# First two projection steps cut into quarters and put between the modulation units of a two-branch mixer layer on eight cores

## The chip, the cores and the metric

The kernel runs on all 8 cores of one Trainium2 chip, each with its own part of the tokens. The metric is the device time of the slowest core in microseconds (us). The cores don't exchange data: each recomputes what it needs of the other cores' tokens.

## What is computed

One layer of a diffusion backbone for 128 context and 2048 latent tokens of width 1024. A conditioning vector gives shift, scale and gate (`mod`). The tokens are normalised, modulated, and go through one wide input projection; a bidirectional matrix-memory branch and a gated MLP branch read its parts.

```python
def mixer_layer(x, mod, C0, n0, m0, n_chunks, norm_g, w_in, b_if, g_sgu, w_s, b_s, w_proj_a, w_proj_b, w_out):
    shift, scale, gate = jnp.split(mod, 3, axis=-1)
    h = rmsnorm(x, norm_g) * (1 + scale[:, None]) + shift[:, None]
    q, k, v, o, z_a, g_if, u, v_b, z_b, g_a, g_b = split_cols(h @ w_in)
    ...
    y_a = jax.nn.sigmoid(o) * h_a * jax.nn.silu(z_a)
    y_b = u * spatial_gate(v_b, g_sgu, w_s, b_s, n_chunks) * jax.nn.silu(z_b)
    merged = jax.nn.sigmoid(g_a) * (y_a @ w_proj_a) + jax.nn.sigmoid(g_b) * (y_b @ w_proj_b)
    return x + gate[:, None] * (merged @ w_out), Cn, nn_, mn
...
        mod_ctx = jax.nn.silu(c_ctx)[None] @ w_ada[l] + b_ada[l]
        mod_lat = jax.nn.silu(c) @ w_ada[l] + b_ada[l]
```

## The kernel before

Each core owns 272 tokens (16 context, 256 latent) and also builds keys and values for the 14 remote chunks of 128 latent tokens. The products are cut into **steps** (`make_steps`, L58): 4 steps `q`, then 24 steps `o`, `z`, `u`, `zb`, `ga`, `gb`, then `kv` and the rest. A projection step makes two output tiles of 128 features for the 272 own tokens. It reads two **weight units** of 128 x 1024 f32 (512 KiB), each with half of the 1024 input features. Each value is held as a high and a low part in fp32r, so one product takes three matmuls (`PASSES`: low weight, low token, high-high); a projection step is 48 matmuls. ScalarE makes the high part of a unit and VectorE the low part (`split` on both engines, L659 and L1219). Steps write `blk[0]` and `blk[1]` in turn; step `s` waits until step `s-2` has been read out (`block_read`).

The units go through a ring of six places. SyncE issues their loads in order (`load`, L474), and a load into a used place waits for `w_used`, which counts finished units on TensorE. The same queue carries the modulation weights, the remote tokens (`load_x`) and the spills.

Before the first projection step stands the **modulation**: 16 units of `w_mod` (m0 to m15), four for each of four feature pairs. TensorE multiplies a unit by the conditioning columns (`mod_products`, L844), in `blk[1]`. After the four units of pair j, VectorE copies the sums (`take_rows`, L1264), TensorE turns rows into columns (`turn_rows`, L929), VectorE adds biases (`make_mod`, L1270 and L1272) and applies scale and shift to the own tokens (`modulate_pair`, L1284), ScalarE makes their high part (`high_pair`, L686), and VectorE the low part (`low_pair`, L1291), which raises `pair_ready`. Pair j is the input features 2j and 2j+1 of every projection product, counted in tiles of 128.

All engines work through lists that are written out by hand; an engine that waits holds up all that stands behind it on its list. Before the change TensorE does all 16 units, then step 0 (`first_products`, L854) with the last turn after its first input tile, and from step 1 on the loop over `STEPS` (`block_products`, L921 for these kinds). Behind the first step a second table sets the **norms of the remote tokens**: `STEP_OF[u]` is the step at which the squares of pair of chunks u are summed on TensorE; squaring, roots, scaling, modulation and the splits of these tokens hang on it at fixed distances.

Of the kernel before, what the change touches and what calls it, by code (L numbers as in the profile page):

```python
# [16 lines left out]
KT = D // P  # L17
H = 4
DH = D // H
# [12 lines left out]
NU = 2 + REM // 2  # L32
# [24 lines left out]
def make_steps():  # L57
    steps, unit = [], 0  # L58
    order = [("q", j) for j in range(4)]
    order += [(k, j) for j in range(4) for k in ("o", "z")] + [(k, j) for j in range(4) for k in ("u", "zb")]  # L60
    order += [(k, j) for k in ("ga", "gb") for j in range(4)] + [("kv", h) for h in range(H)]
    order += [(k, j) for k in ("vb", "kT", "v") for j in range(4)]
    order += [("pb", 0), ("pb", 1), ("gate", 0), ("pb", 2), ("gate", 1), ("pb", 3)]
    order += [(k, j) for k in ("pa", "out") for j in range(4)]
    for kind, j in order:
        n = 4 if kind in ("gate", "kv") else 2
        units = list(range(unit, unit + n))
        unit += n
        for g in range(REM // 2 if kind == "kv" else 1):
            steps.append(Step(kind, j, g, units, len(steps)))  # L70
    return steps, unit
# [60 lines left out]
def build(nc):  # L132
# [34 lines left out]
    with top:  # L167
# [230 lines left out]


        SQUARED_AT, SUMS_AT, ROOTS_AT, SCALED_AT, MODULATED_AT, HIGH_AT, LOW_AT, GATES_AT = ({s: [] for s in range(-1, len(STEPS))} for _ in range(8))  # L400
        STEP_OF = [0, 1] + [3 + (u - 2) * 9 // 4 for u in range(2, NU)]
        for u in range(1, NU):
            SQUARED_AT[STEP_OF[u] - 1].append(u)
            SUMS_AT[STEP_OF[u]].append(u)
            ROOTS_AT[STEP_OF[u] + 1].append(u)
            SCALED_AT[STEP_OF[u] + 2].append(u)

# [18 lines left out]


        X_AT = {i: [] for i in range(len(STEPS))}
        for u in range(3, NU):
            for k in range(2):  # L430
                X_AT[STEP_OF[u] - 4 + k].append((u, k))

        def ahead(s):

            if s.i < FIRST["kv"]:
                return [2 * s.i + 3, 2 * s.i + 4]
            if s.i == FIRST["kv"]:
                return [s.units[-1]]
            return next_units(s)
# [28 lines left out]
        with nc.Block() as block:  # L468

            @block.sync  # L470
            def _(sp):
# [20 lines left out]
                load_mod(0)  # L492
                load_mod(1)
                sp.dma_start(wif, w_if).then_inc(wif_loaded, 16)
                load_mod(2)
                load(0)
                load_mod(3)
                load(1)
                load(2)
                sp.dma_start(x1, x_ctx).then_inc(x_loaded[1], 16)  # L500
                load(3)
                sp.dma_start(cst[:, N_FIRST:], consts[:, N_FIRST:]).then_inc(more_const_loaded, 16)
                load_x(2, 0)
                load_x(2, 1)
                load(4)
                load(5)
                sp.wait_ge(m_used, MOD_UNITS)
                for i in range(FIRST["kv"]):
                    load(RING + 2 * i)
                    if i:  # L510
                        spill(STEPS[i - 1])
                    if RING + 2 * i + 1 < KV_UNITS + RING - 1:
                        load(RING + 2 * i + 1)
                    for u, k in X_AT[i]:
                        load_x(u, k)
                spill(STEPS[FIRST["kv"] - 1])
# [139 lines left out]
            def _(act):  # L656
# [110 lines left out]
                act.wait_ge(wif_loaded, 16)  # L767
                nc.scalar.activation(few_if[0], wif, ACT.Copy).then_inc(wif_hi, 1)
                high_pair(0)
                high_pair(1)  # L770
                split(0)
                high_pair(2)
                split(1)
                high_pair(3)
                split(2)
                for s in STEPS:
                    i = s.i
                    if i:
# [37 lines left out]
            def _(pe):  # L816
# [18 lines left out]
                def mod_products(m):  # L835

                    j, uu = m // PER_PAIR, m % PER_PAIR
                    pe.wait_ge(m_loaded[m], 16)
                    if uu == 0 and j >= 2:
                        pe.wait_ge(rows_taken, j - 1)  # L840
                    half, cols = uu % 2, slice((uu // 2) * DH, (uu // 2 + 1) * DH)
                    for k in range(4):
                        q = 32 * k
                        last = nc.tensor.matmul(blk[1][q:q + 32, j % 2, cols], csil[:, 4 * half + k, :], w_mod_at(m)[:, k * DH:(k + 1) * DH],  # L844
                                                start=(half == 0), stop=(half == 1), tile_position=(0, q))
                    last.then_inc(m_used, 1)

# [9 lines left out]

                def block_products(s, between):
                    b = blk[s.p]
                    if s.i >= 2:  # L860
                        pe.wait_ge(*block_read(STEPS[s.i - 2]))
                    if s.kind == "gate":
                        for uu, n in enumerate(s.units):
                            pe.wait_ge(w_split, n + 1)
# [238 lines left out]
                mod_products(4)  # L1103
                turn_rows(0)
                spread(0)
                for m in range(5, 9):
                    mod_products(m)
                turn_rows(1)
                for m in range(9, 13):
                    mod_products(m)  # L1110
                turn_rows(2)
                for m in range(13, MOD_UNITS):
                    mod_products(m)
                q0 = STEPS[0]
                pe.wait_ge(w_split, 1)
                pe.wait_ge(pair_ready, 1)
                first_products(q0, 0)
                turn_rows(3)
                for K in range(1, KT):
                    if K % 2 == 0:  # L1120
                        pe.wait_ge(pair_ready, K // 2 + 1)
                    if K == 4:
                        last.then_inc(w_used, 1)
                        pe.wait_ge(w_split, 2)
                    last = first_products(q0, K)
                last.then_inc(w_used, 1)

                for s in STEPS:
                    i = s.i
                    if i == 2:  # L1130
                        pe.wait_ge(more_const_loaded, 16)
                    if i:
                        block_products(s, SCALED_AT[i])
                    for u in SUMS_AT[i]:
                        sum_squares(u)
# [60 lines left out]
            def _(dve):  # L1196
# [62 lines left out]
                def take_rows(j):  # L1259

                    dve.wait_ge(m_used, PER_PAIR * (j + 1))
                    if j >= 2:
                        dve.wait_ge(mod_turned, j - 1)
                    nc.vector.tensor_copy(mod_rows[:, j % 2, :], blk[1][:, j % 2, :]).then_inc(rows_taken, 1)  # L1264

                def make_mod(j):

# [372 lines left out]
                take_rows(1)  # L1640
                low_pair(0)
                make_mod(1)
                modulate_pair(1)
                dve.wait_ge(wif_hi, 1)
                nc.vector.tensor_tensor(few_if[1], wif, few_if[0].bitcast(F32), ALU.subtract).then_inc(wif_split, 1)
                low_pair(1)
                take_rows(2)
                split(0)
                make_mod(2)
                modulate_pair(2)  # L1650
                low_pair(2)
                take_rows(3)
                make_mod(3)
                modulate_pair(3)
                split(1)
                low_pair(3)
                split(2)
                for s in STEPS:
                    i = s.i
                    if i:  # L1660
# [209 lines left out]
```

## Time and profile before

| what | value |
|---|---|
| median of 3 runs | 843.11 us (842.21 to 843.41) |
| the profiled execution: its own time | 843.68 us |
| its span on the slowest core (core 2) | 842.1 us |
| spans of the 8 cores | 838.4 to 842.1 us |
| TensorE busy | 811.6 us, 96% of the span |
| VectorE / ScalarE / GpSimd busy | 407.6 / 276.2 / 76.2 us |
| data moved | 107.32 MB, mean 127 GB/s |

The profile is of one execution, on its slowest core. The 1.6 us by which the execution's time exceeds the span lie around the program. A busy share over the whole span says little here: the first 48 us, in which the modulation weights arrive, differ from the rest, where TensorE hardly pauses. So the views to read are those with time in them: the chain of work that ended last, the timeline of an engine, and the table of stretches with the clock that TensorE was granted (1.00 is 2.4 GHz, 0.50 is 1.2 GHz).

### The profile page before, as it was taken

The numbers are of one execution on the slowest core, as the hardware profiler recorded it, in microseconds if no ns is written. First come the engines' busy times: TensorE is split into PE (matmuls) and PEld (weight loads), VectorE is DVE, ScalarE is ACT, GpSimd is POOL, SyncE is SP. The second block draws the span as 40 slices with busy tenths as digits, with TensorE's granted clock in tenths as the row PEclk, the third lists the DMA queues.
The fourth block names the chain that finished last, engine by engine and source line by source line (L and its number), as shares of the span: only waits on it lengthen the run. The fifth ranks groups of instructions, "written<-read, shape, count | busy, mean of one in ns | idle before, by whom it ended". The sixth has DMA issues, their size and how long they took to land.

```text
span 842.1 us, 13180 instructions; the slowest of 8 cores (838.4 to 842.1 us)
## 1 busy us (share of the span) xinstructions
PE 811.6 (96%) x5054; PEld 732.8 (87%) x5054; DVE 407.6 (48%) x686; ACT 276.2 (33%) x403; POOL 76.2 (9%) x77
## 2 busy tenths in 40 slices
PE   3799999999999999999999999999999999999995
PEld 1499999999998888888888888888999999988994
DVE  2566979967342215312422232322533557577763
ACT  1256777675331103111310130111334332235240
POOL 1024533300000000000000000000100000000011
PEclk9789999999999999999999999999999999999997
DMA  8999867646660003100310030002395542356641
GB/s 252 330 272 281 245 220 221 190 141 191 168 187 1 1 0 101 51 1 1 101 51 0 1 100 26 1 0 73 114 310 171 182 128 82 123 172 225 201 131 53
DMA packets 30445, 107.32 MB, mean 127 GB/s; under 512 B 3612, under 2 KB 3868, under 8 KB 29616
## 3 DMA queue, kind: packets, MB, share of 16 engines
q1 hardware_dynamic: 26784, 90.44, 34.8%
q0 software_dynamic: 3312, 14.78, 5.2%
q10 hardware_dynamic: 288, 1.26, 0.7%
q8 instruction: 41, 0.67, 0.3%
q14 instruction: 20, 0.16, 0.1%
HBM read 97.15 MB, written 9.32 MB: 126 GB/s over the span
## 4 chain that ended last, share of the span: by engine, by line
PE 89%; DMA 4%; DVE 3%; SPq 2%; issue 1%; ACT 1%; POOLq 0%; DVEq 0%; ACTq 0%; POOL 0%
PE blk L882 37%; PE blk L921 29%; PE blk L898 8%; PE side L997 5%; DMA mod_b<-w_mod 2%; PE side L970 2%; SPq L479 1%; PE side L1037 1%; PE blk L854 1%; PE side L1035 1%; DMA hrem_raw<-x_rem 1%; PE side L1016 1%; DMA wlo_raw<-w_units 1%; PE side L1057 1%; ACT whi L659 1%
## 5 line engine op out<-in xcount | busy, mean ns | idle before, releaser
L882 PE MATMUL blk<-whi,hrem 128*128 128x512 f32 x896 | 283.1, 392 | 0.0
L882 PEld LDWEIGHTS blk<-whi,hrem 128*128 128x128 f32 x896 | 168.3, 188 | 36.2
L1219 DVE TENSOR_TENSOR wlo<-wlo_raw,whi 128x1024 fp32r<-128x1024 f32 x119 | 151.6, 1295 | 86.3 <-ACT whi L659 84.4
L882 PE MATMUL blk<-wlo,hrem 128*128 128x512 f32 x448 | 174.9, 390 | 0.0
L921 PE MATMUL blk<-hown,whi 128*128 128x272 f32 (+1 forms) x848 | 170.0, 296 | 0.0
L659 ACT ACTIVATE whi<-wlo_raw 128x1024 fp32r<-128x1024 f32 x119 | 122.1, 1051 | 79.4 <-DMA wlo_raw<-w_units 79.4
L921 PEld LDWEIGHTS blk<-hown,whi 128*128 128x128 f32 x848 | 136.5, 188 | 0.2
L1315 DVE SCALAR_TENSOR_TENSOR kslot<-blk,ew,kslot 128x256 fp32r<-128x256 f32 x56 | 27.0, 483 | 216.0 <-ACT vslot L710 216.0
L921 PE MATMUL blk<-hown,wlo 128*128 128x272 f32 (+1 forms) x424 | 127.6, 301 | 0.6 <-DVE stage L1310 0.6
L708 ACT ACTIVATE kslot<-blk,ew 128x256 fp32r<-128x256 f32 x56 | 26.6, 475 | 257.2 <-PE blk L882 242.0
L882 PEld LDWEIGHTS blk<-wlo,hrem 128*128 128x128 f32 x448 | 84.2, 188 | 17.1
L921 PEld LDWEIGHTS blk<-hown,wlo 128*128 128x128 f32 x424 | 79.8, 188 | 1.0 <-issue 0.7
L898 PE MATMUL blk<-whi,hown 128*128 128x256 f32 x384 | 69.9, 282 | 0.0
L898 PEld LDWEIGHTS blk<-whi,hown 128*128 128x128 f32 x384 | 59.4, 188 | 0.1
L898 PE MATMUL blk<-wlo,hown 128*128 128x256 f32 x192 | 54.0, 281 | 0.0
L997 PEld LDWEIGHTS side<-vslot,kslot 128*128 128x128 f32 x336 | 44.1, 190 | 2.3
L997 PE MATMUL side<-vslot,kslot 128*128 128x258 f32 x336 | 44.7, 282 | 0.0
L544 POOL TENSOR_TENSOR hrem_raw<-hrem_raw 128x1024 f32<-128x1024 f32 (+2 forms) x21 | 39.3, 1872 | 15.9 <-ACT hrem_raw L664 13.5
L898 PEld LDWEIGHTS blk<-wlo,hown 128*128 128x128 f32 x192 | 36.1, 188 | 0.0
L580 POOL DMA_DIRECT2D state_d<-run_state x4 | 2.2, 539 | 344.2 <-DVE run_state L1374 344.2
L921 PE MATMUL blk<-hown,whi_end 128*128 128x272 f32 x144 | 27.6, 289 | 0.0
L699 ACT ACTIVATE stage<-blk 128x544 f32<-128x544 f32 x20 | 12.4, 622 | 40.0 <-PE blk L921 40.0
(267 smaller groups left out, 1006.3 us busy)
## 6 DMA issues: line engine op xcount, KB each, us to landing
wlo_raw<-w_units SPq DMA_DIRECT2D x119, 512.0 KB, 4.4
hrem_raw<-x_rem SPq DMA_DIRECT2D x14, 512.0 KB, 7.5
mod_a<-w_mod SPq DMA_DIRECT2D x12, 512.0 KB, 15.2
own_d<-stage SPq DMA_DIRECT2D x20, 272.0 KB, 4.8
wlo_end_raw<-w_units SPq DMA_DIRECT2D x9, 512.0 KB, 4.4
run_state<-state POOLq DMA_DIRECT2D x4, 514.0 KB, 5.2
state_d<-run_state POOLq DMA_DIRECT2D x4, 514.0 KB, 4.1
Sh<-state_d POOLq DMA_DIRECT2D x4, 514.0 KB, 4.6
```

The lines of the kernel that those rows point to most:

```text
L479: sp.dma_start(w_mod_at(m), w_mod[m]).then_inc(m_loaded[m], 16)
L544: op = nc.gpsimd.tensor_tensor(lower, lower, upper, ALU.add)
L659: nc.scalar.activation(w_part(0, n), w_raw(n), ACT.Copy).then_inc(w_hi, 1)
L699: nc.scalar.activation(stage[n % 3], b[:, :, 0:TOK], ACT.Sigmoid).then_inc(stage_act if s.kind in BY_ACT else z_sig, 1)
L708: nc.scalar.activation(kslot[m % SLOTS][0], b[:, c, 0:DH], ACT.Copy, scale=ew[:, 2 * s.g + c, s.j:s.j + 1])
L882: last = nc.tensor.matmul(b[:, c, :], hrem[l][:, 2 * s.g + c, K, :], w_part(r, n)[:, k * 512:(k + 1) * 512], start=(K == 0 and q == 0), st ...
L898: last = nc.tensor.matmul(out, hown[l][:, K, lo:lo + P], w_part(r, n)[:, k * DH:(k + 1) * DH], start=(K == 0 and q == 0), stop=(K == KT - ...
L921: last = nc.tensor.matmul(b[:, f, 0:hi - lo], w_part(l, n)[:, k * DH + f * P:k * DH + (f + 1) * P], src[r][:, K, lo:hi], start=(K == 0 and ...
L970: last = nc.tensor.matmul(side[1][:, 0:w], few[:, at:at + P], src, start=(K == 0 and r == 1), stop=(K == KT - 1 and r == 0))
L997: last = nc.tensor.matmul(side01[:, a, 0:DV], kslot[m % SLOTS][l][:, a * P:(a + 1) * P], vslot[m % SLOTS][r], start=(c == 0 and q == 0), s ...
L1219: nc.vector.tensor_tensor(w_part(1, n), w_raw(n), w_part(0, n).bitcast(F32), ALU.subtract).then_inc(w_split, 1)
L1315: nc.vector.scalar_tensor_tensor(out=kslot[m % SLOTS][1], in0=b[:, c, 0:DH], scalar=ew[:, 2 * s.g + c, s.j:s.j + 1], in1=kslot[m % SLOTS][ ...
```

## The change

The first two steps of `q` share their first-half units: step 0 reads units 0 and 2, step 1 units 1 and 3. Each of the two steps is cut into four **quarters** of 12 matmuls (`pair(s, j)`: input pair j). The quarters stand on TensorE's list between the last eight modulation units. The modulation sums go to the banks `side[2]` and `side[3]`, since `blk[1]` now takes step 1. On the load queue units 0 and 1 stand ahead of m8, and unit 2 ahead of m12; the remote tokens of u = 2 move from ahead of unit 4 to behind units 6 and 8. `STEP_OF` becomes 0, 2, 4, 6, ... 16 (before: 0, 1, 3, 5, 7, 9, 12, 14, 16).

```diff
-        units = list(range(unit, unit + n))
+        units = [j, j + 2] if kind == "q" and j < 2 else list(range(unit, unit + n))
...
-        STEP_OF = [0, 1] + [3 + (u - 2) * 9 // 4 for u in range(2, NU)]
+        STEP_OF = [0, 2] + [4 + 2 * (u - 2) for u in range(2, NU)]
         for u in range(1, NU):
-            SQUARED_AT[STEP_OF[u] - 1].append(u)
+            SQUARED_AT[STEP_OF[u] - 1 if u > 1 else 0].append(u)
...
-        for u in range(3, NU):
+        for u in range(2, NU):
             for k in range(2):
                 X_AT[STEP_OF[u] - 4 + k].append((u, k))
 
         def ahead(s):
 
+            if s.i < 2:
+                return ([4, 5], [6])[s.i]
...
                 sp.dma_start(wif, w_if).then_inc(wif_loaded, 16)
+                load(0)
+                load(1)
                 load_mod(2)
-                load(0)
+                load(2)
                 load_mod(3)
-                load(1)
-                load(2)
+                load(3)
+                load(4)
                 sp.dma_start(x1, x_ctx).then_inc(x_loaded[1], 16)
-                load(3)
+                load(5)
                 sp.dma_start(cst[:, N_FIRST:], consts[:, N_FIRST:]).then_inc(more_const_loaded, 16)
-                load_x(2, 0)
-                load_x(2, 1)
-                load(4)
-                load(5)
-                sp.wait_ge(m_used, MOD_UNITS)
...
                 high_pair(0)
+                split(0)
+                split(1)
                 high_pair(1)
-                split(0)
+                split(2)
                 high_pair(2)
-                split(1)
+                split(3)
                 high_pair(3)
-                split(2)
...
-                        last = nc.tensor.matmul(blk[1][q:q + 32, j % 2, cols], csil[:, 4 * half + k, :], w_mod_at(m)[:, k * DH:(k + 1) * DH],
+                        last = nc.tensor.matmul(side[2 + j % 2][q:q + 32, cols], csil[:, 4 * half + k, :], w_mod_at(m)[:, k * DH:(k + 1) * DH],
...
+                def pair(s, j):
+
+                    pe.wait_ge(pair_ready, j + 1)
+                    pe.wait_ge(w_split, s.units[j // 2] + 1)
+                    first_products(s, 2 * j)
+                    last = first_products(s, 2 * j + 1)
+                    if j % 2:
+                        last.then_inc(w_used, 1)
+
+                q0, q1 = STEPS[0:2]
+                mod_products(8)
+                pair(q0, 0)
+                mod_products(9)
+                pair(q1, 0)
+                mod_products(10)
+                mod_products(11)
                 turn_rows(2)
-                for m in range(13, MOD_UNITS):
-                    mod_products(m)
...
+                pair(q0, 1)
+                mod_products(12)
+                pair(q1, 1)
+                mod_products(13)
+                mod_products(14)
+                pair(q0, 2)
+                mod_products(15)
                 turn_rows(3)
...
+                pair(q1, 2)
+                pair(q0, 3)
+                pair(q1, 3)
...
                 low_pair(0)
                 make_mod(1)
+                split(0)
                 modulate_pair(1)
+                split(1)
+                low_pair(1)
...
-                low_pair(1)
                 take_rows(2)
-                split(0)
+                split(2)
                 make_mod(2)
                 modulate_pair(2)
                 low_pair(2)
                 take_rows(3)
                 make_mod(3)
                 modulate_pair(3)
-                split(1)
+                split(3)
                 low_pair(3)
-                split(2)
```

How the instructions stand now, at three places. First TensorE around the last modulation units, before the change (L844 is a modulation unit, four matmuls each, L929 a turn, L854 step 0):

```order
L844 MATMUL blk1<-mod_b,csil 32x256 x4
L929 MATMUL side01<-cst,mod_rows 128x2 x4
L844 MATMUL blk1<-mod_b,csil 32x256 x12
L854 MATMUL blk0<-hown0,wlo 128x272
L854 MATMUL blk0<-hown1,whi 128x272
L854 MATMUL blk0<-hown0,whi 128x272
L854 MATMUL blk0<-hown0,wlo 128x272
L854 MATMUL blk0<-hown1,whi 128x272
L854 MATMUL blk0<-hown0,whi 128x272
L929 MATMUL side01<-cst,mod_rows 128x2 x4
L854 MATMUL blk0<-hown0,wlo 128x272
```

And with the change, from the end of the quarter for pair 2 of step 0 on (L846 is a modulation unit, L930 the turn, L856 a quarter):

```order
L856 MATMUL blk0<-hown0,wlo 128x272
L856 MATMUL blk0<-hown1,whi 128x272
L856 MATMUL blk0<-hown0,whi 128x272
L846 MATMUL side3<-mod_b,csil 32x256 x4
L930 MATMUL side01<-cst,mod_rows 128x2 x4
L856 MATMUL blk1<-hown0,wlo 128x272
L856 MATMUL blk1<-hown1,whi 128x272
L856 MATMUL blk1<-hown0,whi 128x272
```

The last unit, m15, stood ahead of all projection matmuls; now five quarters (60 matmuls) stand ahead of it, and three behind its turn. Next VectorE at the last pair, before the change (L1264 takes the rows, L1270 and L1272 make the modulation, L1284 applies it, L1219 is a split, L1291 the low part of the tokens):

```order
L1264 COPY mod_rows<-blk 128x512
L1270 TENSOR_TENSOR modT<-side,cst 128x8
L1272 SCALAR_TENSOR_TENSOR modA<-modT,cst 128x4
L1284 TENSOR_SCALAR hown_raw<-hown_raw,modA,modT 128x16
L1284 TENSOR_SCALAR hown_raw<-hown_raw,modA,modT 128x256
L1284 TENSOR_SCALAR hown_raw<-hown_raw,modA,modT 128x16
L1284 TENSOR_SCALAR hown_raw<-hown_raw,modA,modT 128x256
L1219 TENSOR_TENSOR wlo<-wlo_raw,whi 128x1024
L1291 TENSOR_TENSOR hown<-hown_raw,hown 128x2x272
L1219 TENSOR_TENSOR wlo<-wlo_raw,whi 128x1024 x3
```

There the order of kinds is the same with the change (the split is then that of unit 3 instead of unit 1). At the second pair two splits come in, of units 0 and 1, around the modulation (L1282 and L1284 make it, L1296 applies it, L1231 is a split, L1303 the low part):

```order
L1282 TENSOR_TENSOR modT<-side01,cst 128x8
L1284 SCALAR_TENSOR_TENSOR modA<-modT,cst 128x4
L1231 TENSOR_TENSOR wlo<-wlo_raw,whi 128x1024
L1296 TENSOR_SCALAR hown1_raw<-hown1_raw,modA,modT 128x16
L1296 TENSOR_SCALAR hown1_raw<-hown1_raw,modA,modT 128x256
L1296 TENSOR_SCALAR hown1_raw<-hown1_raw,modA,modT 128x16
L1296 TENSOR_SCALAR hown1_raw<-hown1_raw,modA,modT 128x256
L1231 TENSOR_TENSOR wlo<-wlo_raw,whi 128x1024
L1303 TENSOR_TENSOR hown1<-hown1_raw,hown0 128x2x272
```

What moved: unit 0 was split after the rows of pair 2 had been taken; now units 0 and 1 are split before the tokens of pair 1 are ready.

## Rows read from the trace of the kernel before

**Rows 1.** Busy time by stretch, core 2; then PEclk, DMA share and GB/s.
```profile
60.00:200.00 140.00, 139.39 (x1065) 137.29 (x1064) 110.57 (x107) 99.77 (x123) 48.42 (x28) 1.00 0.72 218
```
**Rows 2.** Chain that ended last up to 57 us, core 2: start, us, what.
```profile
14.40 19.51 DMA mod_b<-w_mod
...
34.15 0.64 PE blk L844 x8
...
42.45 8.14 PE blk L854 x42
50.59 6.05 PE blk L921 x48
```
**Rows 3.** The same chain on core 3, its last whole step.
```profile
47.98 6.05 PE blk L921 x48
```
**Rows 4.** Stretches of core 2 (PE busy comes first, PEclk third from the end).
```profile
28.10:31.40 3.30, 3.30 (x28) 1.51 (x27) 1.88 (x9) 0.66 (x1) 0.00 (x0) 0.50 0.95 314
31.50:34.80 3.30, 0.65 (x9) 0.27 (x9) 2.30 (x3) 0.98 (x1) 0.00 (x0) 1.00 1.03 326
34.90:38.20 3.30, 3.30 (x24) 2.12 (x25) 1.39 (x6) 0.00 (x0) 0.00 (x0) 0.50 0.98 330
...
45.10:48.40 3.30, 3.30 (x17) 3.30 (x16) 3.26 (x4) 2.73 (x3) 0.43 (x1) 0.50 1.00 330
```
**Rows 5.** A stretch of core 3, same columns.
```profile
42.00:46.00 4.00, 3.30 (x27) 3.11 (x26) 3.81 (x8) 2.45 (x3) 0.00 (x0) 1.00 1.00 309
```
**Rows 6.** TensorE's timeline, core 2: start, us, instruction, [idle before <- releaser].
```profile
27.41 1.28 PE L929 MATMUL side<-cst,mod_rows 128*128 128x2 f32 x8 [1.80 <-DVE mod_rows L1264]
...
34.15 0.64 PE L844 MATMUL blk<-mod_b,csil 128*32 128x256 f32 x8 [2.73 <-DMA mod_b<-w_mod]
34.72 1.77 PE L929 MATMUL side<-cst,mod_rows 128*128 128x2 f32 x8
36.42 2.88 PE L844 MATMUL blk<-mod_b,csil 128*32 128x256 f32 x24
...
43.14 0.43 PE L854 MATMUL blk<-hown,wlo 128*128 128x272 f32 x1
...
43.82 0.43 PE L854 MATMUL blk<-hown,wlo 128*128 128x272 f32 x1
```
**Rows 7.** VectorE's timeline, core 2.
```profile
27.52 0.73 DVE L1291 TENSOR_TENSOR hown<-hown_raw,hown 128x544 fp32r<-128x544 f32 x1 [0.26 <-ACT hown L686]
...
32.58 1.23 DVE L1219 TENSOR_TENSOR wlo<-wlo_raw,whi 128x1024 fp32r<-128x1024 f32 x1
...
39.77 0.68 DVE L1264 COPY mod_rows<-blk 128x512 f32<-128x512 f32 x1
42.56 0.17 DVE L1270 TENSOR_TENSOR modT<-side,cst 128x8 f32<-128x8 f32 x1 [2.11 <-PE side L929]
...
43.10 1.13 DVE L1284 TENSOR_SCALAR hown_raw<-hown_raw,modA,modT 128x16 f32<-128x16 f32 x4
```
**Rows 8.** ScalarE's timeline, core 2: high parts of a unit and of a pair.
```profile
40.08 1.06 ACT L659 ACTIVATE whi<-wlo_raw 128x1024 fp32r<-128x1024 f32 x1 [1.06 <-DMA wlo_raw<-w_units]
44.33 0.66 ACT L686 ACTIVATE hown<-hown_raw 128x544 fp32r<-128x544 f32 x1 [3.19 <-DVE hown_raw L1284]
```
**Rows 9.** DMA view, core 2, from 11 to 40 us.
```profile
DMA packets 2744, 9.54 MB, mean 329 GB/s; under 512 B 307, under 2 KB 436, under 8 KB 2742
```
**Rows 10.** Page, DMA issues: the remote tokens.
```profile
hrem_raw<-x_rem SPq DMA_DIRECT2D x14, 512.0 KB, 7.5
```
**Rows 11.** The one wait of TensorE from 55 to 145 us, core 2.
```profile
131.75 0.36 PE L921 MATMUL blk<-hown,wlo 128*128 128x272 f32 x1 [0.61 <-DVE stage L1310]
```
**Rows 12.** VectorE's timeline ahead of that wait.
```profile
125.35 2.34 DVE L1248 TENSOR_TENSOR hrem_raw<-hrem_raw,side 128x1024 f32<-128x1024 f32 x2
127.61 2.42 DVE L1296 TENSOR_TENSOR hrem<-hrem_raw,hrem 128x1024 fp32r<-128x1024 f32 x2
...
130.77 0.73 DVE L1310 TENSOR_TENSOR stage<-stage 128x544 f32<-128x544 f32 x1
```

More of the change, by code:

```diff
@@ L513, in _ @@
                         load(RING + 2 * i + 1)
+                    if i == STEP_OF[3] - 4:
+                        sp.wait_ge(m_used, MOD_UNITS)
                     for u, k in X_AT[i]:
@@ L859, in block_products @@
                     b = blk[s.p]
-                    if s.i >= 2:
-                        pe.wait_ge(*block_read(STEPS[s.i - 2]))
+                    pe.wait_ge(*block_read(STEPS[s.i - 2]))
                     if s.kind == "gate":
@@ L1105, in _ @@
                 spread(0)
-                for m in range(5, 9):
+                for m in range(5, 8):
                     mod_products(m)
                 turn_rows(1)
-                for m in range(9, 13):
-                    mod_products(m)
-                turn_rows(2)
-                for m in range(13, MOD_UNITS):
[L1113 to L1117, printed above, removed]
-                turn_rows(3)
[L1119 to L1126, printed above, removed]
+                def pair(s, j):
[12 more added lines that the diff above has]
+                mod_products(11)
+                turn_rows(2)
+                pair(q0, 1)
[5 more added lines that the diff above has]
+                mod_products(15)
+                turn_rows(3)
+                pair(q1, 2)
+                pair(q0, 3)
+                pair(q1, 3)
                 for s in STEPS:
@@ L1131, in _ @@
                         pe.wait_ge(more_const_loaded, 16)
-                    if i:
+                    if i >= 2:
                         block_products(s, SCALED_AT[i])
@@ L1263, in take_rows @@
                         dve.wait_ge(mod_turned, j - 1)
-                    nc.vector.tensor_copy(mod_rows[:, j % 2, :], blk[1][:, j % 2, :]).then_inc(rows_taken, 1)
+                    nc.vector.tensor_copy(mod_rows[:, j % 2, :], side[2 + j % 2]).then_inc(rows_taken, 1)
                 def make_mod(j):
```

## The prediction, made before the changed kernel was timed

> **What bounds the kernel.** I read the table of stretches first: from 60 to 200 us TensorE is busy 139.39 of 140 us at full clock [rows 1], and the one wait from 55 to 145 us is 0.61 us [rows 11]. Behind the start, then, the time is TensorE's own work, and the change leaves that work as it is. What can move is the instant at which TensorE has finished steps 0 and 1 and begins step 2. I call it T. The chain gives it for core 2, the slowest: 50.59 + 6.05 = 56.64 us [rows 2]. A microsecond on T is a microsecond on the time, unless a later wait hides it.
>
> The chain also tells what made T [rows 2]: the DMA of unit m12 (landed at 14.40 + 19.51 = 33.9 us), then TensorE without a break. It idled 2.73 us before m12 [rows 6], and that hole is what the change wants to fill. The clock is the second thing to read: half in 28.1 to 31.4 us, full in 31.5 to 34.8, half from 34.9 to 48.4 [rows 4], so step 0 (42.45 to 50.59) ran mostly at half rate. On core 3 the clock was full from 42 us on [rows 5], and its T was 47.98 + 6.05 = 54.03 [rows 3].
>
> **Prices.** A quarter is 12 matmuls. At half clock three of them take 43.82 - 43.14 = 0.68 us [rows 6], so a quarter 2.72; at full clock 48 take 6.05 [rows 2], so a quarter 1.51. A modulation unit is 2.88 / 3 = 0.96 at half [rows 6]; at full, the 0.64 of a lone one [rows 2] is the upper end and half of 0.96 the lower: I take 0.5. A turn is 1.77 at half, 1.28 the shorter one [rows 6]. Taking rows is 0.68, making the modulation 43.10 - 42.56 = 0.54, applying it 1.13, a split 1.23, the low part 0.73 [rows 7]; ScalarE needs 1.06 for a unit, 0.66 for a pair [rows 8].
>
> **Moved on the load queue.** At 329 GB/s [rows 9] a unit takes 524,288 / 329,000 = 1.6 us. Units 0 and 1 ahead of m8 put m8 to m11 two places (3.2 us) later; m12 to m15 also, as only unit 0 stood ahead of them before. m12 lands at 37.1, m15 three units later at 41.9. Unit 0 takes the place of m8, five places ahead of m12's old one: 33.9 - 8.0 = 25.9, unit 1 at 27.5. By the sum below each is used later than it lands, so these shifts cost nothing; cover gone, they would cost 3.2.
>
> **The start, walked through.** Up to the second turn nothing changes: it ends at 27.41 + 1.28 = 28.7 [rows 6]; pair 0 is ready at 27.52 + 0.73 = 28.25 [rows 7]. VectorE makes the second modulation by 29.3, then splits unit 0 by 30.5. That is the first quarter's last wait (m8 fits before it): it starts at 30.6. The split of unit 1, behind the applying of pair 1, is done at 30.5 + 1.13 + 1.23 = 32.9.
>
> From 30.6 TensorE does, up to the end of m15: five quarters, seven units, a wait of 1.0 (0.3 to notice, 0.68 for the rows) and a turn. Then comes a piece in which it has little to do, as all three quarters left need either unit 3's low part or pair 3: rows 0.9, turn 1.28, make 0.54, apply 1.13, split of unit 3 1.23, together 5.1 (5.6 with the slow turn). The turn is all the work in it. The low part of pair 3 (0.73) hides behind the first quarter that follows. Then three quarters.
> - All at full clock: 30.6 + 5 x 1.51 + 7 x 0.5 + 1.0 + 1.28 + 0.4 (wait for unit 1) = 44.3; + 5.1 + 4.5 = 53.9.
> - All at half: 30.6 + 5 x 2.72 + 7 x 0.96 + 1.0 + 1.77 = 53.7; + 5.6 + 8.16 = 67.5.
> - Half up to 40, then full: two quarters and m9 to m11 end at 38.9, rows 39.9, turn 41.2, three quarters and four units 47.7; + 5.1 = 52.8; + 4.5 = 57.3 if the clock stays, + 8.16 = 61.0 if it falls in the piece of waiting.
>
> Why half up to 40: after the hole, TensorE worked from 34.15 on; core 3 had full clock by 42, core 2 not before 48.4 [rows 4, 5], some 6 to 14 us later. The dense work now starts at 30.6, so 37 to 45; 40 is near the middle. Why it falls: a hole of 2.73 us was followed by half clock [rows 4, 6], and here 5.1 us hold only a turn. I let 27 of the last 36 matmuls run at half, since that hole was followed by a long half stretch: 52.8 + 27 x 0.227 + 9 x 0.126 = **60.0**, or +3.4 on core 2. With the clock up at 36 or 45 (2.0 less, 2.5 more) this case spans 58.0 to 62.5.
>
> In short: the change fills one hole of 2.73 us, but m15, done at 39.3 before (36.42 + 2.88), comes behind 60 projection matmuls, and its 5 us of turn, modulation and split, which step 0 covered, stand bare.
>
> **Behind T.** Units 4 and 5 are landed long before; their low parts follow that of pair 3 (53.5) and take 2.5, done near 57, ahead of 60. Reading out step 0 (one short ScalarE instruction) fits into the last quarter. The second chunk of u = 2 now queues behind unit 9, which waits for T; it lands some 7.5 us later [rows 10], is squared in step 3 and summed at the end of step 4, about 18 us after T: covered. The norms of u = 2 to 5 come a step later, those behind them stay. VectorE, now with scaling and reading out in the same steps, has at its fullest (step 12) two splits 2.46, scaling 2.34, two low parts 2.42 and a readout of two operations like the 0.73 one [rows 7, 12]: 8.7 us in a step of at least 6.05, but 4.9 (two splits, two low parts) in the next one, and TensorE needs the readout a whole step later. The old wait of 0.61 came from such a heap [rows 11, 12]. So: -0.6 if it goes, up to +1.5 if a worse one comes; I take 0. The `side` banks cost nothing: each is read out before the remote norms use it.
>
> **Sum.** 60.0 - 56.64 = +3.4. The profiled execution took 843.68 us, 0.57 above the median of 843.11. So 847.1 for such an execution, **846.5** for the median.
>
> **Rivals.**
> - *The clock stays up through the waiting, or rises early.* T = 57.3, or 55.3 with full clock from 36: +0.7 to -1.3, 841.8 to 843.8, no change. For it: quarters between the units keep TensorE busy. Against: row and hole above.
> - *Early release, faster.* If the quarters bring full clock at 30.6 and it never falls, T is 53.9: -2.7, 840.4. It decides if full clock holds both before 37 and from 50 on. The Trainium skill, page "TensorE: Matmul & The Clock Gate", section "Part 1: The HAM clock gate (the "warmup" mystery)", says that the throttled state is the default and that activity releases it; by that rule work put 8 us earlier would release it earlier. The trace agrees that it rose only after unbroken work, and also that it fell after the hole. Against this rival stands that the slack behind m15 remains at any clock, and core 3 with its early clock was already at 54.03 [rows 3].
> - *Worse.* Half clock nearly all the way (T up to 67.5, 853), or VectorE's heap in steps 12 to 18 turning into waits of 1 to 3 us on top: 848 to 853. For it: core 2 stayed at half 14 us [rows 4].
> - *It does not act:* were landings the bound, the 3.2 us of later m15 would move T to 59.8, like my forecast but with waits on DMA; the sums say that m15 lies landed 5 us when it is used.
>
> **Chances.** A measurement here tells 0.2%, 1.7 us, from no change. Forecast 0.62 (844.5 to 849.0), no change by the clock 0.20, early release 0.07, worse 0.11. Slower than 844.8: nearly all of the forecast and the worse case, 0.71. Faster than 841.4: 0.08. The rest, 0.21, is the same. The range from 842.5 to 850.0 leaves out early release and the bad half of the worse case, and the edges of the others.
>
> **What would show it.** Right: TensorE ends m15 near 47 us, waits on VectorE for rows and for the split of unit 3 with about 4 us idle between 47 and 53, granted clock 0.50 in part of the last three quarters, and step 2 starts near 60 on the slowest core; from there the stretches look like before. Wrong: full clock from 36 on without a fall, m15 done by 44, or step 2 before 57. A wait of TensorE on a DMA behind m8 would refute the sums of the load queue; a new wait on the readouts in steps 12 to 18 the zero that I put there.

## The result, and the profile after

The change takes **845.31 us** (median of 12 executions, 844.06 the fastest) where the kernel before takes 842.04 on the same chip: a ratio of **1.0039** (95% interval 1.0027 to 1.0050). That is slower by 3.3 us, at a forecast of +3.4. In some executions the cores of one die ran at a lower granted clock for part of the program: the ratios leave out those that it slowed by over 1%, and where all executions of a run were so (e5, e8, e9, the first tries of e4 and e7) no ratio is read and spans are those of the other die's four cores.

The profiled execution took 845.6 us. Spans by core (columns: span, mean granted clock):

```profile
core 0: 844.0 us, clock 0.985
core 1: 840.4 us, clock 0.991
core 2: 840.2 us, clock 0.985
...
core 4: 842.4 us, clock 0.990
```

The chain of waits of core 0, the slowest, up to step 2 (start, us, what), beside [rows 2]:

```profile
30.02 3.05 PE blk L856 x12
...
33.63 1.71 PE blk L856 x12
...
44.78 1.70 PE blk L856 x12
46.48 0.61 PE side L846 x8
...
47.26 0.70 DVE mod_rows L1276
...
48.09 1.04 PE side L930 x8
...
50.90 1.15 DVE wlo L1231
...
52.18 6.83 PE blk L856 x36
59.01 3.02 PE blk L922 x24
```

T, the start of step 2, is 59.01 us where core 2 had 56.64 before. m15 (at 46.48) is the last unit; behind it TensorE waits for VectorE to take its rows, turns them, and waits again for the modulation and the split of unit 3. The timeline of TensorE on core 0 has the two holes (last brackets: idle before, releaser):

```profile
48.09 1.02 PE L930 MATMUL side<-cst,mod_rows 128*128 128x2 f32 x8 [1.04 <-DVE mod_rows L1276]
52.18 0.56 PE L856 MATMUL blk<-hown,wlo 128*128 128x272 f32 x1 [3.06 <-DVE wlo L1231]
52.54 0.66 PE L856 MATMUL blk<-hown,whi 128*128 128x272 f32 x2
...
57.09 0.41 PE L856 MATMUL blk<-hown,whi 128*128 128x272 f32 x2
```

Two matmuls take 0.66 us up to 56.6 and 0.41 from 57.09 on. The stretches of core 0 show the same in the clock (PE busy comes first, PEclk third from the end):

```profile
34.00:38.00 4.00, 2.96 (x33) 2.18 (x31) 1.45 (x2) 1.06 (x1) 0.00 (x0) 1.00 1.02 351
38.00:43.00 5.00, 5.00 (x32) 3.93 (x32) 2.56 (x8) 1.71 (x2) 0.00 (x0) 0.68 1.00 338
43.00:50.00 7.00, 5.08 (x50) 3.65 (x48) 1.25 (x5) 0.00 (x0) 0.00 (x0) 0.99 0.96 329
50.00:57.00 7.00, 4.82 (x22) 4.85 (x23) 5.45 (x8) 3.50 (x4) 3.02 (x3) 0.51 0.03 12
57.00:60.00 3.00, 3.00 (x27) 3.00 (x26) 0.72 (x1) 2.40 (x4) 0.35 (x1) 1.00 0.20 16
60.00:200.00 140.00, 140.00 (x1070) 137.83 (x1069) 110.49 (x111) 100.52 (x121) 48.02 (x29) 1.00 0.74 226
```

From 60 to 200 us TensorE is busy 140.00 of 140 us; before it was 139.39 [rows 1]. All its waits on core 0 up to 150 us (line, releaser: us, times, longest):

```profile
PE side L846 <- DMA mod_a<-w_mod: 12.9, 3, 11.7
PE blk L856 <- DVE wlo L1231: 4.3, 2, 3.1
PE side L930 <- DVE mod_rows L1276: 3.9, 3, 1.8
```

The only DMA in it is `mod_a`, the buffer of m0 to m11, waited for at the start; the wait of 0.61 us near 130 us [rows 11] is gone, here and on the other seven cores. What was ahead of it then [rows 12] has moved apart: VectorE now reads out first and scales after.

```profile
128.46 0.99 DVE L1322 TENSOR_TENSOR stage<-stage 128x544 f32<-128x544 f32 x1
129.38 2.35 DVE L1231 TENSOR_TENSOR wlo<-wlo_raw,whi 128x1024 fp32r<-128x1024 f32 x2
131.65 2.34 DVE L1260 TENSOR_TENSOR hrem_raw<-hrem_raw,side 128x1024 f32<-128x1024 f32 x2
```

T on all cores, with its two parts in the change, the end of m15 and the rest from there to T. From here on T is the start of step 1's readout by ScalarE, some 0.1 us behind the chain's instant; where ScalarE was still busy and came late to it (cores 3 and 7 before, four cores of e9), T is the chain's instant plus 0.1:

```
core             0     1     2     3     4     5     6     7    median
before  T      54.55 55.92 56.74 54.13 54.04 55.15 55.40 54.68   54.9
change  T      59.10 56.80 57.32 57.82 58.09 57.22 56.79 56.83   57.3
change  m15    47.1  45.5  45.8  46.6  46.8  45.3  45.5  45.6    45.7
change  rest   12.0  11.3  11.6  11.2  11.3  11.9  11.3  11.2    11.3
```

The span less T is 785.0 us in the mean over the cores before and 783.7 after. So T cost 2.4 us, on the slowest core and in the median, and what lies behind T gave 0.6 us or somewhat more back. The two profiled executions differ by 845.6 - 843.68 = 1.9 us, the medians by 3.3: the slowest of eight cores sets an execution's time, and over the 11 executions of the change that the ratio uses that core's span lay between 842.5 and 845.7 us. The profiled execution of the kernel before happened to be a long one: at 843.68 us it lies above all 11 that the ratio uses (840.83 to 843.41).

### The profile page after: what moved, and what is told of

It is laid out like the page before. It is cut to its first block, busy times and chain, and to the rows that moved or that the text cites. A ratio compares the mean times of both kernels' runs of the same rounds, so it can differ in the third digit from the quotient of the medians.

```text
span 844.0 us, 13188 instructions; the slowest of 8 cores (839.7 to 844.0 us)
## 1 busy us (share of the span) xinstructions
PE 810.8 (96%) x5054; PEld 731.5 (87%) x5054; DVE 406.5 (48%) x686; ACT 276.1 (33%) x403; POOL 75.8 (9%) x77
## 4 chain that ended last, share of the span: by engine, by line
PE 94%; DMA 2%; DVE 2%; issue 1%; ACT 0%; SPq 0%; POOLq 0%; DVEq 0%; ACTq 0%; POOL 0%
PE blk L883 37%; PE blk L922 31%; PE blk L899 8%; PE side L998 5%; PE blk L856 2%; PE side L971 2%; PE side L1038 2%; DMA mod_a<-w_mod 1%; PE side L1036 1%; PE side L1017 1%; PE side L846 1%; DMA wlo_raw<-w_units 1%; PE side L930 1%; PE side L954 1%; PE blk L870 1%
## 5 line engine op out<-in xcount | busy, mean ns | idle before, releaser
L1231 DVE TENSOR_TENSOR wlo<-wlo_raw,whi 128x1024 fp32r<-128x1024 f32 x119 | 150.9, 1290 | 80.0 <-ACT whi L660 77.9
L922 PE MATMUL blk<-hown,whi 128*128 128x272 f32 (+1 forms) x816 | 164.0, 297 | 0.0
L922 PEld LDWEIGHTS blk<-hown,whi 128*128 128x128 f32 x816 | 131.5, 188 | 0.2
L922 PE MATMUL blk<-hown,wlo 128*128 128x272 f32 (+1 forms) x408 | 123.2, 302 | 0.0
L922 PEld LDWEIGHTS blk<-hown,wlo 128*128 128x128 f32 x408 | 76.8, 188 | 0.4
L545 POOL TENSOR_TENSOR hrem_raw<-hrem_raw 128x1024 f32<-128x1024 f32 (+2 forms) x21 | 38.6, 1839 | 10.7 <-ACT hrem_raw L665 8.4
```

What stands on the lines that cost most here:

```text
L545: op = nc.gpsimd.tensor_tensor(lower, lower, upper, ALU.add)
L922: last = nc.tensor.matmul(b[:, f, 0:hi - lo], w_part(l, n)[:, k * DH + f * P:k * DH + (f + 1) * P], src[r][:, K, lo:hi], start=(K == 0 and ...
L1231: nc.vector.tensor_tensor(w_part(1, n), w_raw(n), w_part(0, n).bitcast(F32), ALU.subtract).then_inc(w_split, 1)
```

## The experiments

The theory: m15 comes too late, its chain of rows, turn, modulation and split lies bare, and the clock falls in it. Rivals: the split of unit 3 alone is at fault; the clock alone; the spacing of the norms.

### The split of unit 3 earlier (e1)

```diff
                 take_rows(3)
+                split(3)
                 make_mod(3)
                 modulate_pair(3)
-                split(3)
                 low_pair(3)
```

> VectorE splits unit 3 before it makes the last modulation, so the quarter of step 1 for pair 2 can run while the last pair is being made. Theory (the bare piece behind m15 is the cost): TensorE's wait of 3.06 us behind the last turn shrinks to about 1.5 (the quarter fills the rest), step 2 starts 1.5 to 3 us earlier than with the change, at 55 to 57 us on the slowest core; ratio to the kernel before 1.001 (0.9995 to 1.0025). Rival (later landings, or work behind step 1, are the cost): step 2 starts earlier but the time stays, ratio 1.0035 to 1.0045.

Measured: 845.18 us against 843.95, ratio 1.0014 (1.0005 to 1.0023). T by core 55.0 to 58.9, median 57.6, slowest 58.9 where 55 to 57 was expected: a miss, though the ratio lies in its range. The wait itself did shrink. TensorE's timeline, core 0:

```profile
49.08 0.36 PE L856 MATMUL blk<-hown,wlo 128*128 128x272 f32 x1
49.28 0.44 PE L856 MATMUL blk<-hown,whi 128*128 128x272 f32 x2
...
50.42 0.66 PE L856 MATMUL blk<-hown,whi 128*128 128x272 f32 x2
...
52.59 0.57 PE L856 MATMUL blk<-hown,wlo 128*128 128x272 f32 x1 [0.84 <-DVE hown L1303]
```

A quarter now stands right behind the turn, and 0.84 us of waiting is left of 3.06. But the clock falls within that quarter (0.44 becomes 0.66), the next hole follows, and two matmuls take 0.66 us until past 56. The rest behind m15 is 10.7 us on six cores: of the 2.2 us of wait, 0.6 came through. On cores 5 and 6 the clock fell sooner and was back for the last 24 matmuls; there the rest is 9.0. m15's end, which the edit does not touch, lies at 46.8 in the median, 1.1 later than in the change's execution, since the clock rose a microsecond or two later in this one. So T is no better, though the step is.

### m15 one quarter earlier as well (e2)

```diff
                 mod_products(14)
-                pair(q0, 2)
                 mod_products(15)
+                pair(q0, 2)
                 turn_rows(3)
```

with the split of e1.

> As the run with the early split, and unit m15 stands ahead of the quarter of step 0 for pair 2 instead of behind it. Theory (m15 is late because quarters stand ahead of it): the wait of 1.04 us ahead of the last turn vanishes, the turn ends about 1 us earlier, the wait behind it is at most 2 us, step 2 starts at 53 to 55.5 us; ratio 0.9985 (0.997 to 1.0005). Rival (m15 is bound by its landing): a wait of TensorE on the DMA of m15 of 1 us or more appears and the ratio is that of the run with the early split.

Measured: 843.26 us, ratio 0.9987 (0.9976 to 0.9998). T median 55.2, slowest 56.4, where 53 to 55.5 was expected; the ratio lies in its range. m15 ends at 45.1 in the median, 1.7 ahead of e1. The quarter hides the taking of the rows: no wait ahead of the last turn is left, but 2.0 us behind the quarter that follows it (`PE blk L856 <- DVE hown L1303: 2.0, 1, 2.0` among core 0's waits). The rest is 10.8 to 11.0 us on five cores, whose clock fell within the 24 matmuls behind that wait, and 9.4 on the three whose clock stayed.

### Matmuls that nobody reads, in the holes (e3, e8)

```diff
                 mod_products(15)
+                fill(7)
                 turn_rows(3)
+                fill(20)
                 pair(q1, 2)
```

`fill(n)` issues n matmuls of a projection's shape into a free `side` bank. e8 has the split of e1, `fill(7)` ahead of the turn and `fill(8)` behind `pair(q1, 2)`. No other work is touched.

> The changed kernel with 27 matmuls more that nobody reads (7 ahead of the last turn, 20 behind it), which fill the two waits and nothing else. Theory (of the 2 to 3 us lost, a part is the clock that falls because of the waits): the granted clock stays 1.00 from 43 us on, the last 36 matmuls take 4.5 us instead of 6.0 to 6.8, step 2 starts 1.5 to 2.3 us earlier than with the change; ratio 1.0018 (1.0005 to 1.003). Rival (the clock falls whatever is done, or its share is small): ratio 1.0035 to 1.005.

> The run with the early split alone, whose clock fell 1.5 to 2 us sooner than with the change, with 15 matmuls more that nobody reads (7 ahead of the last turn, 8 ahead of the quarter that waits for pair 3). Theory (the early split won its 1.5 us of waiting and the fall of the clock took them back): the granted clock stays 1.00 from 43 us on, step 2 starts at 54.5 to 56.5 us on the slowest core; ratio 1.0 (0.999 to 1.001). Rival (the quarter that the split lets in front is not what bounds): step 2 at 57 us or later, ratio 1.0014 or above.

e3: 846.1 us, ratio 1.0025 (1.0013 to 1.0037). The chain and a stretch of core 0:

```profile
51.84 4.74 PE blk L856 x36
```

```profile
50.00:57.00 7.00, 6.55 (x53) 6.36 (x52) 5.27 (x8) 5.33 (x7) 3.36 (x3) 1.00 0.20 75
```

The same 36 matmuls as the change's 6.83 us take 4.74, at full clock, with a wait of 0.45 us ahead of them that the filler could not hide. The rest behind m15 is **9.9 us on all eight cores**, for 11.2 to 12.0: 1.4 us in the median, and that is the clock alone, as the chain behind m15 is as long as before. T fell by 0.6 us in the median (56.7, slowest 58.7) where 1.5 to 2.3 was expected, since m15 ended at 46.8 in this execution, as in e1. The ratio lies in the theory's range, but its interval reaches the rival's. Slower than the kernel before all the same: the clock is a part of the loss, not the whole.

e8: the rest is **9.0 us on all eight cores** (T median 55.3, slowest 56.0, in the range expected), where e1, the same order without filler, has 10.7 on six. So the earlier split is worth 9.9 - 9.0 = 0.9 us if the clock stays and the clock 1.7 us once the split is early. No ratio stands for e8; the mean span of its cores 4 to 7 is 839.6 us, where the kernel before has 840.9 on the same chip (6 and 7 executions), so it is no slower.

### All units first (e6, e7)

```diff
                 pair(q0, 1)
-                mod_products(12)
+                for m in range(12, MOD_UNITS):
+                    mod_products(m)
                 pair(q1, 1)
-                mod_products(13)
-                mod_products(14)
-                pair(q0, 2)
-                mod_products(15)
                 turn_rows(3)
+                pair(q0, 2)
                 pair(q1, 2)
```

e6 has the split of e1; e7 leaves the split where the change has it.

> The split of unit 3 early, and m12 to m15 all ahead of the second quarter of step 1; that quarter and the next of step 0 stand around the last turn. Theory: m15 ends near 42 us (bound by its landing at 40 to 41.5), the last turn at 44.5, step 2 starts at 51 to 53.5 us, 1.5 to 3 us earlier than in the kernel before; ratio 0.997 (0.9955 to 0.999). Rival (quarters between the units cannot gain, since the time behind step 1 gives back what is won ahead of it): step 2 earlier by as much, ratio 0.999 to 1.001, with new waits of TensorE behind 55 us.

> The run with all units first, but with the split of unit 3 where the change has it, behind the applying of the last modulation. Theory (the order on TensorE makes the gain, the split's place little): the wait behind the quarters is 1 to 1.6 us instead of 0.5, step 2 starts at 52 to 54 us; ratio 0.9955 (0.9945 to 0.997). Rival (the early split is half of the gain): step 2 starts at 54.5 us or later, ratio 0.998 or above.

> All units first, split of unit 3 late, a second time, for the same reason. There step 2 started at 52.4 to 53.6 us, 0.4 us later than with the early split. Theory (the order on TensorE makes the gain): ratio 0.9955 (0.9945 to 0.997). Rival (the early split is half of the gain): ratio 0.998 or above.

e6: **839.3 us, ratio 0.9949 (0.9936 to 0.9962)**, faster than both kernels, and by more than the range expected. T is 51.6 to 52.8, median 52.3: m15 ends at 42.9 in the median, 2.8 us ahead of the change, and the rest is 9.4 us on all cores. The chain of core 0:

```profile
39.83 3.36 PE side L846 x32
43.19 1.70 PE blk L856 x12
44.88 0.80 PE side L930 x8
...
48.31 0.74 DVE hown L1301
...
49.29 3.25 PE blk L856 x24
52.54 6.05 PE blk L922 x48
```

m12 to m15 are done at 43.19. One quarter covers the rows, two cover modulation, high and low part of pair 3; 0.49 us of waiting is left, and the 24 matmuls behind it take 3.25 us, full rate. From T 56.74 to 52.79 on the slowest core is -3.95, with the wait of [rows 11] gone (on all cores here too) another -0.6: together 4.6, and the medians differ by 843.95 - 839.3 = 4.7.

e7, timed twice: the second try has a ratio of 0.998 (0.9962 to 0.9998), outside the theory's range, into which its interval reaches, and at the bound that the rival set. T fits the theory but for one core at 54.4: medians 52.7 and 52.9, with a wait of 1.44 us for 0.49 and a rest of 10.4 us for 9.4. Compared with the kernel before on the same chip, the mean span of cores 4 to 7 in the first try is 837.5 us for 840.9 (11 and 7 executions) and that of cores 0 to 3 in the second 836.6 for 838.4 (11 and 23); e6 has 836.4 for 839.9. So the late split costs 1.0 us of rest, and the order on TensorE makes 1.8 to 3.3 of e6's 3.5 us, half of it or more; the record does not tell it closer.

### The norms' spacing alone, the quarters alone (e4, e5)

e4 puts only the new step table into the kernel before:

```diff
-        STEP_OF = [0, 1] + [3 + (u - 2) * 9 // 4 for u in range(2, NU)]
+        STEP_OF = [0, 2] + [4 + 2 * (u - 2) for u in range(2, NU)]
-            SQUARED_AT[STEP_OF[u] - 1].append(u)
+            SQUARED_AT[STEP_OF[u] - 1 if u > 1 else 0].append(u)
```

> The kernel before with the new spacing of the remote norms and nothing else. Theory (the spacing takes away the wait of 0.61 us on the readout near 130 us and changes nothing else): no wait of TensorE between 60 and 750 us, step 2 starts where it did (54 to 57 us), the span behind it is 0.6 to 1.2 us shorter; ratio 0.999 (0.9985 to 1.0). Rival (the wait went only because step 2 came later): the wait of 0.6 us is there again near 130 us and the ratio is 1.000 or above.

> The kernel before with the new spacing alone, a second time, as cores of one die were slowed in the first. There the wait of 0.61 us near 130 us was gone on all eight cores and step 2 started where it did. Theory: the same here, and 0.6 to 1.0 us less; ratio 0.999 (0.998 to 1.0). Rival (the wait was hidden by other work in later steps): no wait, but ratio 1.0 to 1.001.

The first try shows no wait from 60 to 200 us either. The second: 842.81 us against 843.19, ratio 0.9997 (0.9984 to 1.0011). T as before (median 54.6), no wait of TensorE from 60 to 200 us on any core, the span less T 783.8 us in the mean. So the spacing takes the wait of 0.61 us away; that this shortens the time isn't shown, the interval holds it and holds zero. Core by core it does seem to come through: the mean span of cores 0 to 3 is 837.4 us, where the kernel before has 838.4 on the same chip (12 and 23 executions).

e5 keeps the change's quarters and puts the units u from 2 on back to their old steps, with u = 2 loaded early:

```diff
-        STEP_OF = [0, 2] + [4 + 2 * (u - 2) for u in range(2, NU)]
+        STEP_OF = [0, 2] + [3 + (u - 2) * 9 // 4 for u in range(2, NU)]
```

> The change with the old spacing of the remote norms of u = 2 to 8 and their early loads. Theory (quarters cost 2 to 3 us at the start, spacing gives 0.6 back): step 2 starts at 56.5 to 59.5 us, the wait of 0.6 us near 133 us is back; ratio 1.0045 (1.0035 to 1.0055). Rival (the wait went because step 2 came later or the loads were reordered): no such wait, ratio 1.0039 as with the whole change.

> The change with the old spacing, a second time, for the same reason. There the wait near 130 us did not come back, and another of 0.8 to 1.5 us came on the sum of squares of u = 2 near 71 us. Theory as it now stands (with step 2 late and the queue reordered, the old spacing asks for u = 2 too early): that wait again on all cores, step 2 at 56.5 to 59 us; ratio 1.0045 (1.0035 to 1.006). Rival (the wait was the slowed die's doing): no wait near 71 us, ratio 1.003 to 1.004.

The time rises by more than the 4 us expected: the mean span of cores 4 to 7 in the first try is 846.0 us, where the kernel before has 840.9 on the same chip, and that of cores 0 to 3 in the second 844.8 for 838.4. The wait near 130 us did not come back, and one of 0.8 to 1.6 us stands near 71 us, on all cores of the first try and seven of the second. This mixture is not the old spacing: u = 1 and u = 2 stand one step apart in it, which neither kernel has. Its chain on core 0, then two stretches:

```profile
69.76 1.67 POOL hrem_raw L547
71.42 0.25 issue
71.67 0.58 PE side L947 x4
72.25 3.89 PE blk L924 x18
```

```profile
70.00:73.00 3.00, 1.52 (x11) 1.36 (x10) 1.47 (x3) 2.19 (x3) 1.75 (x2) 0.93 0.98 283
73.00:76.00 3.00, 3.00 (x16) 3.00 (x15) 2.32 (x3) 2.16 (x2) 2.82 (x2) 0.51 0.95 302
```

GpSimd sums the squares of u = 2 until 71.42 us, TensorE waits 1.5 us for them, and the clock falls to half once more (0.51 from 73 to 76 us). So a heap of norms can cost; it is the one that this mixture makes, and it says nothing of the quarters alone.

### The hole ahead of m12 filled, in the kernel before (e9)

```diff
-                for m in range(9, 13):
+                for m in range(9, 12):
                     mod_products(m)
+                pe.wait_ge(pair_ready, 1)
+                for _ in range(14):
+                    nc.tensor.matmul(side[3][:, 0:TOK], hown[0][:, 0, 0:P], hown[0][:, 0, 0:TOK], start=True, stop=True)
+                mod_products(12)
```

> The kernel before with 14 matmuls that nobody reads (pair 0's tokens times themselves, into a free bank) in the hole ahead of unit m12; nothing else is changed. Theory A (the hole costs little by itself, since m12 has to land anyway, but it lets the clock fall to half, and that costs): the half-clock stretch that the profile of before has from about 35 us to as late as 48 us is gone or over by 38 us on all cores, steps 0 and 1 end at 53 to 54.5 us on all eight cores instead of 54 to 56.6, and the time falls by 1 to 2.5 us (ratio 0.997 to 0.999), with the old order of the work and no quarters at all. Rival B (the clock is not up to the hole: it falls behind it whether TensorE is fed or not): half clock as before, steps 0 and 1 end at 54 to 57 us, ratio 0.999 to 1.001. Rival C (the filler itself delays m12): m12 starts over 0.5 us later than before on most cores and the ratio is above 1.0.

Theory A fell. T is 51.8 to 55.9, median 54.4, where before had 54.9; four of the cores lie above the 54.5 that A allowed. (Step 1 took up to 6.5 us for 6.05 on five cores, so up to 0.5 us of their T is not the edit's.) The mean span of cores 0 to 3 is 840.2 us, where the kernel before has 840.3 on the same chip (6 and 8 executions): no gain there. m12 starts 0.9 us later on one core, up to 0.6 later or 1.0 earlier on the others, which also speaks against C. Behind the filler the clock is full, as A has it, but on six cores it is half again by 42 us. Core 2, by stretch, and the turn in the middle one:

```profile
35.00:38.00 3.00, 2.64 (x33) 1.58 (x33) 1.46 (x6) 0.63 (x1) 0.00 (x0) 1.00 1.00 324
38.00:42.00 4.00, 2.85 (x17) 2.65 (x16) 2.08 (x6) 1.08 (x2) 0.00 (x0) 0.77 1.03 331
42.00:45.00 3.00, 3.00 (x15) 3.00 (x14) 2.96 (x6) 2.20 (x3) 0.00 (x0) 0.50 1.02 344
```

```profile
39.60 1.33 PE L929 MATMUL side<-cst,mod_rows 128*128 128x2 f32 x8 [1.15 <-DVE mod_rows L1268]
```

With the hole before m12 filled, the last turn comes sooner than VectorE has its rows, TensorE waits 1.15 us there, and the half-rate stretch follows that wait. On core 2 it was moved, not removed; cores 5 and 7 fell without a wait at that turn, behind waits of 1.7 and 1.3 us on the units, so which wait the clock answers to isn't shown. B (the clock falls as before) doesn't hold either: cores 0 and 6 kept it, at T 51.8 and 52.1. The chain of core 0:

```profile
42.36 3.24 PE blk L854 x24
45.60 6.05 PE blk L921 x48
51.65 0.12 PE side L944 x2
```

That is 2.8 and 3.3 us sooner than the same cores before, of which 1.0 and 0.6 us is an earlier m12, and as early as e6. So in the old order, too, the half-rate stretch is worth some 2 to 3 us, an estimate from these two cores; no run keeps the clock up on all eight in that order.

## Why the prediction was right, step by step

- **What bounds.** T and nothing behind it: borne out. The stretch from 60 to 200 us is full in both kernels, and over e1, e2, e3 and e6, whose T has medians from 52.3 to 57.6 us, the span less T stays at 783.7 to 784.3 in the mean. One execution's T is a rough guide to the median time all the same: e3 has T 0.9 us earlier than e1 on the same chip and takes 0.9 us longer.
- **The load queue.** Right. m15 lands at 39.9 us (41.9 forecast) and is used at 46.4; no wait on a DMA behind m8. "It does not act" is refuted.
- **The walk.** The first quarter starts at 30.02 (30.6 forecast), no quarter waits for unit 1, m15 ends at 47.09 (47.7), the bare piece up to the next quarter lasts 52.18 - 47.09 = 5.09 (5.1). The main step of the forecast, that bare piece, is right to a tenth.
- **The clock's rise.** Forecast half up to 40 us. By the matmuls' own durations, the first quarter ran at half on every core (12 in 3.06 us) and the second at full from about 34 us, 35 at the latest. The Trainium skill's rule of the rival, page "TensorE: Matmul & The Clock Gate", section "Part 1: The HAM clock gate (the "warmup" mystery)", by which activity releases the clock, agrees: before, with less work ahead of 39 us, the clock was not full for good until 39.5 to 48.5 us. On core 0 the clock then fell again from 39.6 to 43.3 us, behind a wait of 1.04 us for the second last turn: so core 0 came out near the forecast's 47.7 by another path, which is luck, and the other cores ended m15 0.3 to 1.8 us sooner.
- **The clock's fall.** Right on all eight cores: behind m15 each ran its next matmuls at half rate. Mis-sized: the last 36 took 6.83 us on core 0 and 6.04 to 6.71 on the others; with 27 at half 7.26 were forecast. On core 0, half rate up to about 56.8 us gives 4.6 / 0.227 = 20. That and m15's end 0.6 sooner make T 59.0 for 60.0: a term of +2.4 and not +3.4. e3 (rest 9.9 for 11.3 us) shows that the clock was the cause of 1.4 us, e1 and e8 that it decides what a shorter wait gives.
- **Behind T.** Forecast 0, bounds -0.6 to +1.5. It was the lower bound, the wait of [rows 11] gone, or beyond: the span less T fell by 1.4 us in the mean of the profiled executions, of which the wait explains 0.6. The runs with the new spacing spread from 783.7 to 784.3, and of the kernel before one such mean is at hand, so the rest can be chance; e4, where the same fall is seen, measured no gain by its ratio that can be told from zero.
- **The sum.** +2.4 - 0.6 = +1.8 agrees with the two profiled executions (+1.9). The medians' +3.3 matches the forecast's +3.4 better than its terms do, and that is luck: the forecast started from an execution that was 843.68 - 842.04 = 1.6 us longer than the kernel's median as it was later timed (the change's profiled one is 0.3 above its own), and a forecast 1.5 us too large for the profiled pair made up for it.
- **The rivals.** "Clock stays up" was the nearest miss: it did rise early, as that rival said, but didn't stay. "Early release" needed full clock before 37 us, which came, and from 50 on, which did not come. "Worse" did not come: no wait stands in steps 12 to 18; e5 shows that a heap can be built elsewhere, near 71 us. (Its T of 67.5 would have given 854 us, not 853; no chance hangs on that.)

What the change got wrong is one place in an order: it put quarters, which can wait, ahead of the unit that begins the longest chain. e6 makes the same cut, moves two of the five quarters behind that unit and splits unit 3 earlier, and T falls by 2.6 us in the median (54.9 to 52.3) where the change added 2.4; e7, with the order alone, has 52.9. How much of this gain over the kernel before is the clock isn't separated: it was full by 36 us in e6, and half again around 41 us on two cores only.

## What to carry to other kernels

Work cut small as filler belongs behind the start of the longest dependent chain, not ahead of it: issue the producer first, then let the filler cover what other engines make of it (the change +0.39%, the other order with the split earlier -0.51%, the order alone -0.2%). A wait on this engine can cost its own length and then the half rate of what follows, so a hole shortened but not closed can give little, as in e1 (0.6 of 2.2 us on six of eight cores). When you fill one hole, look for the next dependence that now comes too soon, as on core 2 of e9.

## What the runs showed of the hardware

- Waits of 1.0 to 1.2 us, with busy time on both sides, were followed by half clock within a few microseconds on some cores (core 0 of the change after 39.6 us, core 2 of e9 by 41) and not on others at the same place; after e2's wait of 2.0 us five cores fell to half and three did not.
- In the change's trace the granted clock of five cores reads 1.00 from 30 to 33 us, while their matmuls took 0.66 us for two, which is the half rate; the durations are the surer sign. Core 1, its stretch's clock being 1.00:

```profile
32.22 0.66 PE L856 MATMUL blk<-hown,whi 128*128 128x272 f32 x2
...
33.74 0.42 PE L856 MATMUL blk<-hown,whi 128*128 128x272 f32 x2
```

- Matmuls that nobody reads cost nothing in a hole (from the end of m15 to the quarter behind the split 5.13 us on core 0 of e3, 5.09 in the change) and kept the full rate: 36 matmuls in 4.74 us for 6.83.
